# Gated outputs and decayed keys turned by DMA, with a reordered opening and sample norm

### What is the reference?

```python
def gla_mixer(h, s0, w_in, w_a_up, b_a_up, g_onorm, w_out):
    q, k, v, gate, a_low = split(h @ w_in)
    log_a = log_sigmoid(a_low @ w_a_up + b_a_up) / 16
    # per chunk: cum = cumsum(log_a)
    #   o = (masked q k^T with decay) v + (q * exp(cum)) state
    #   k_dec = k * exp(last - cum)
    #   state = exp(last) * state + k_dec^T v
    o = rmsnorm(o, g_onorm)
    return (o * silu(gate)) @ w_out, state

def cmlp_mixer(h, ...):
    u, v, gate = split(h @ w_in)
    v = layernorm(v)
    mixed = causal_w_spatial @ v + b_spatial      # in chunks of 128
    return (u * mixed * silu(gate)) @ w_out, v

def trunk(x, ...):
    x = x + gla_mixer(rmsnorm(x))
    x = x + cmlp_mixer(rmsnorm(x))
    return rmsnorm(x)
```

### What was edited?

The turns of the gated outputs (16 tiles and the sample) and of the decayed keys of tiles 4 to 16 become DMA transposes that ScalarE issues on its own queue, from SBUF to SBUF; the keys of tiles 0 to 3 stay on TensorE. VectorE's copies of them go, and TensorE waits for the DMA's semaphore. Around it the lists are reordered: the sums of squares of tiles 0 and 1 are folded by VectorE and those of 2 and 3 go unfolded to TensorE (the other way round before); the gates of tile 4 come ahead of the output projections of tiles 1 and 2; the gated output comes ahead of the state update in each stage; and in stage 12 the norm of the sample comes ahead of two weight casts. At the step into layer 2, the gated output of the last tile comes ahead of the layer norm. The last rows of a small weight arrive in one transfer in place of two.

```diff
 TensorE
         def gla_S(t):
-            pe.wait_ge(kdec_dve, t + 1)
+            if t < NPRO:
+                pe.wait_ge(kdec_dve, t + 1)
+            else:
+                pe.wait_ge(kdec_in, 16 * (t - NPRO + 1))
...
-        def gla_ogT(t):
-            fresh(pe, "ogT", t)
-            pe.wait_ge(og_dve, 4 * t)
-            transposes(banks_bf[bk("ogT", t)], og, 8).then_inc(ogT_pe, 1)
...
         def gla_out(t, j):
-            pe.wait_ge(ogT_dve, t)
+            pe.wait_ge(ogT_in, 16 * t)
...
-        gla_ogT(1)
         gla_out(1, 0)
         gla_out(1, 1)
-        gla_ogT(2)
+        h_rsum(5)
+        gla_g(4, 0)
+        gla_g(4, 1)
         gla_o(3)
+        gla_S(3)
         gla_out(2, 0)
         gla_out(2, 1)
-        gla_S(3)
         for s in range(NPRO, NT):
             if s > NPRO:
                 gla_alow(s)
                 gla_scores(s - 1)
-                gla_kdec(s - 1)
                 gla_v(s, 0)
                 gla_gate_up(s)
                 gla_o(s - 1)
+                gla_v(s, 1)
                 gla_S(s - 1)
-                gla_v(s, 1)
-            h_rsum(s + 1)
-            gla_g(s, 0)
-            gla_g(s, 1)
-            gla_ogT(s - 1)
-            if s == S1 + 1:
-                sample_ogT()
+            if s > NPRO:
+                h_rsum(s + 1)
+                gla_g(s, 0)
+                gla_g(s, 1)
...
 ScalarE
+        def gla_ogT(t):
+            act.wait_ge(og_dve, 4 * t)
+            if t > 1:
+                act.wait_ge(out_pe, 2 * (t - 1))
+            act.dma_start_transpose(out=ogT[:, :, :], in_=og).then_inc(ogT_in, 16)
+
+        def gla_kdec(t):
+            act.wait_ge(kd_dve, t + 1)
+            act.wait_ge(S_pe, t - 1)
+            act.dma_start_transpose(out=four(kdec), in_=flat(kdT)).then_inc(kdec_in, 16)
+
+        def sample_ogT():
+            act.wait_ge(ogs_dve, 4)
+            act.dma_start_transpose(out=ogT_s[:, :, :], in_=og_s).then_inc(ogTs_in, 16)
...
-            if s >= WB0:
+            if s > WB0:
                 cast_B(5 * (s - WB0) + 5)
             gla_gate(s, 0)
+            gla_ogT(s - 1)
             gla_gate(s, 1)
             exp_table(s - NPRO + 2)
-            if s >= WB0:
+            if s > WB0:
                 cast_B(5 * (s - WB0) + 7)
...
             if s == S1:
                 sample_rms()
+                cast_B(5)
+                cast_B(7)
+            gla_kdec(s)
         gla_rms(NT - 1)
         h_rs(NT + 1)
+        mlp_gate(0, 0)
+        gla_ogT(NT - 1)
+        mlp_gate(0, 1)
         cast_B(31)
         mlp_ws(0)
         h_square(NT + 2)
-        mlp_gate(0, 0)
-        mlp_gate(0, 1)
 VectorE
                 gla_scT(s - 1)
-                gla_kdec(s - 1)
                 gla_scan(s)
+                gla_og(s - 1)
                 gla_S(s - 1)
-            gla_og(s - 1)
             h_scale(s + 1)
-            gla_ogT(s - 1)
...
         mlp_stats(0, 0)
         mlp_stats(0, 1)
+        gla_og(NT - 1)
         mlp_ln(0)
+        cast_B(30)
         gla_S(NT - 1)
-        gla_og(NT - 1)
         h_scale(NT + 1)
-        cast_B(30)
         sample_vs()
-        gla_ogT(NT - 1)
         mlp_const(0)
+        mlp_const(1)
```

More of the change, by code:

```diff
@@ L81, in build @@
     alow_d = din("w_alow", [128, 128])
-    gwau_d = din("gla_w_a_up", [16, 512])
-    gbau_d = din("gla_b_a_up", [1, 512])
+    gwau_d = din("waug_rows", [17, 512])
     wB_d = din("w_cmlp", [32, 128, 1024])
@@ L279, in build @@
     x1_out = [sem("x1_out%d" % i) for i in range(NX)]
-    cst_in, vec_in, wau_in, bau_in, ws_in, alow_in = [sem(n) for n in (
-        "cst_in", "vec_in", "wau_in", "bau_in", "ws_in", "alow_in")]
+    cst_in, vec_in, wau_in, ws_in, alow_in = [sem(n) for n in (
+        "cst_in", "vec_in", "wau_in", "ws_in", "alow_in")]
     lng_in, lnb_in, bs_in = sem("lng_in"), sem("lnb_in"), [sem("bs_in0"), sem("bs_in1")]
@@ L305, in build @@
     q_pe, k_pe, qt_dve, kt_dve, kd_dve = [sem(n) for n in ("q_pe", "k_pe", "qt_dve", "kt_dve", "kd_dve")]
-    kr_pe, kdec_dve = sem("kr_pe"), sem("kdec_dve")
+    kr_pe, kdec_dve, kdec_in = sem("kr_pe"), sem("kdec_dve"), sem("kdec_in")
     sc_pe, sc_dve = sem("sc_pe"), sem("sc_dve")
@@ L309, in build @@
     rs4_act, og_dve = sem("rs4_act"), sem("og_dve")
-    ogT_pe, ogT_dve, out_pe, x1_dve = sem("ogT_pe"), sem("ogT_dve"), sem("out_pe"), sem("x1_dve")
+    ogT_in, out_pe, x1_dve = sem("ogT_in"), sem("out_pe"), sem("x1_dve")
     mask_dve, Sbf_act, Ss_pe, Ss_dve, oS_pe, oTs_act = [sem(n) for n in (
         "mask_dve", "Sbf_act", "Ss_pe", "Ss_dve", "oS_pe", "oTs_act")]
-    os_pe, rs4s_act, ogs_dve, ogTs_pe, ogTs_dve, outs_pe, x1s_dve = [sem(n) for n in (
-        "os_pe", "rs4s_act", "ogs_dve", "ogTs_pe", "ogTs_dve", "outs_pe", "x1s_dve")]
+    os_pe, rs4s_act, ogs_dve, ogTs_in, outs_pe, x1s_dve = [sem(n) for n in (
+        "os_pe", "rs4s_act", "ogs_dve", "ogTs_in", "outs_pe", "x1s_dve")]
     vv_pe, bn_dve, vn_dve, vs_dve, wsr_act = [sem(n) for n in ("vv_pe", "bn_dve", "vn_dve", "vs_dve", "wsr_act")]
@@ L345, in emptied @@
             "S": lambda: (S_dve, 4 * c + 2 * j + 2),
-            "ogT": lambda: (ogT_dve, t),
             "out": lambda: (x1_dve, 2 * c + j + 1),
@@ L350, in emptied @@
             "os": lambda: (ogs_dve, 2 * t + 2),
-            "ogTs": lambda: (ogTs_dve, 1),
             "outs": lambda: (x1s_dve, t + 1),
@@ L465, in h_rsum @@
             ps = fresh(pe, "rs", i)
-            if i < 2:
-                if i == 0:
-                    pe.wait_ge(init_pool, 6)
+            if i == 0:
+                pe.wait_ge(init_pool, 6)
+            if i in (2, 3):
                 pe.wait_ge(sqh_act, i + 1)
@@ L474, in h_rsum @@
                 return
-            if i < NPRO:
-                pe.wait_ge(add_dve, 3 * (i - 2) + 3)
+            if i < 2:
+                pe.wait_ge(add_dve, 3 * i + 3)
             else:
@@ L606, in sample_o @@
                 done.then_inc(os_pe, 1)
[L608 to L611, removed]
         def sample_out(j):
             ps = fresh(pe, "outs", j)
-            pe.wait_ge(ogTs_dve, 1)
+            pe.wait_ge(ogTs_in, 16)
             columns(ps, ogT_s, w_out_A[j]).then_inc(outs_pe, 1)
@@ L675, in _ @@
         gla_alow(1)
+        h_rsum(2)
         gla_gate_up(1)
-        h_rsum(2)
         gla_v(1, 0)
@@ L680, in _ @@
         gla_alow(2)
+        gla_v(2, 0)
         gla_gate_up(2)
-        gla_v(2, 0)
         gla_alow(3)
+        gla_v(3, 0)
         gla_gate_up(3)
-        gla_v(3, 0)
         gla_v(0, 1)
@@ L767, in _ @@
         gla_scores(NT - 1)
-        gla_kdec(NT - 1)
         mlp_v(0, 0)
@@ L772, in _ @@
         gla_S(NT - 1)
+        mlp_g(0, 0)
         h_rsum(NT + 1)
+        mlp_g(0, 1)
+        mlp_u(0, 0)
         mlp_const(0)
         mlp_const(1)
-        mlp_g(0, 0)
-        mlp_g(0, 1)
-        gla_ogT(NT - 1)
-        mlp_u(0, 0)
         mlp_u(0, 1)
@@ L1021, in gla_rms @@
             if c > 0:
-                act.wait_ge(ogT_pe, c)
+                act.wait_ge(ogT_in, 16 * c)
             for h in range(4):
@@ L1090, in _ @@
         act.dma_start(out=alow_st[:, :], in_=alow_d).then_inc(alow_in, 16)
-        act.dma_start(out=waug_st[0:16, :], in_=gwau_d).then_inc(wau_in, 16)
-        act.dma_start(out=waug_st[16:17, :], in_=gbau_d).then_inc(bau_in, 16)
+        act.dma_start(out=waug_st[0:17, :], in_=gwau_d).then_inc(wau_in, 16)
         act.wait_ge(init_pool, 5)
@@ L1103, in _ @@
         gla_v(0, 0)
+        h_rs(2)
         gla_softplus(1)
-        h_rs(2)
+        cast_A(5)
         gla_v(1, 0)
         h_rs(3)
+        gla_v(2, 0)
         gla_softplus(2)
-        cast_A(5)
-        gla_v(2, 0)
-        gla_softplus(3)
         gla_expq(0)
@@ L1114, in _ @@
         gla_v(3, 0)
+        gla_softplus(3)
+        cast_A(9)
         gla_v(0, 1)
-        cast_A(9)
         gla_expk(1)
@@ L1143, in _ @@
         gla_softplus(4)
-        gla_rms(2)
+        gla_ogT(1)
         gla_v(4, 0)
         gla_v(4, 1)
+        h_square(5)
+        gla_rms(2)
+        gla_ogT(2)
         for s in range(NPRO, NT):
-            h_square(s + 1)
+            if s > NPRO:
+                h_square(s + 1)
             if S0 <= s < S1:
                 sample_cast(2 * (s - S0))
+            if s == S1 + 1:
+                sample_ogT()
             if s > NPRO:
@@ L1222, in init @@
             dve.wait_ge(wau_in, 16)
-            dve.wait_ge(bau_in, 16)
             dve.tensor_copy(out=waug[0:17, :], in_=waug_st[0:17, :]).then_inc(init_dve, 1)
@@ L1252, in h_sum @@
                 if k > 0:
-                    dve.wait_ge(add_dve, 3 * (i - 2) + k)
+                    dve.wait_ge(add_dve, 3 * i + k)
                 dve.tensor_tensor(out=sq_buf(i)[:, 0:n], in0=sq_buf(i)[:, 0:n], in1=sq_buf(i)[:, n:2 * n],
@@ L1299, in gla_kt @@
             dve.wait_ge(ek_act, 2 * t + 2)
-            if t > 0:
+            if 0 < t <= NPRO:
                 dve.wait_ge(kr_pe, t)
+            elif t > NPRO:
+                dve.wait_ge(kdec_in, 16 * (t - NPRO))
```

(32 more changed lines are left out.)

### What does the profiler show before the change?

One profiled execution on the slowest core, in us unless ns is written; L12 is line 12 of the kernel. 1 busy time (PEld: TensorE's weight loads), 2 busy tenths in 40 slices (PEclk: granted clock), 3 DMA queues, 4 the chain that ended last, 5 costly groups with the idle time before them and its releaser, 6 DMA issues.

```text
span 662.3 us, 20381 instructions; the slowest of 8 cores (654.3 to 662.3 us)
## 1 busy us (share of the span) xinstructions
PE 605.8 (91%) x7434; PEld 478.5 (72%) x7434; DVE 421.3 (64%) x777; ACT 365.4 (55%) x724; POOL 277.1 (42%) x287
## 2 busy tenths in 40 slices
PE   3779977999999999969999679999999999999984
PEld 3438546776777777747777478888888888888874
DVE  2854755677666777537666674666666666666653
ACT  3454565386666677467777524444545555455441
POOL 2533923221232332246465223555565444455540
PEclk9889988799999999989999988999999999999997
DMA  8946753335555453464456832022222222221001
GB/s 237 329 162 202 226 170 129 115 136 180 195 186 173 186 192 128 162 202 159 150 191 216 290 109 93 34 65 66 66 65 66 65 66 66 73 82 74 33 35 64
DMA packets 25283, 90.04 MB, mean 136 GB/s; under 512 B 2897, under 2 KB 3537, under 8 KB 25186
## 3 DMA queue, kind: packets, MB, share of 16 engines
q1 hardware_dynamic: 24864, 88.62, 39.9%
q10 hardware_dynamic: 322, 0.12, 0.1%
HBM read 61.99 MB, written 26.74 MB: 134 GB/s over the span
## 4 chain that ended last, share of the span: by engine, by line
PE 86%; DVE 6%; issue 3%; ACT 2%; DMA 2%; POOL 0%; POOLq 0%; DVEq 0%; ACTq 0%; SPq 0%
PE ps L431 46%; PE ps L425 26%; PE ps L437 2%; PE ps L582 1%; PE ps L549 1%; PE ps L487 1%; PE ps L471 1%; PE ps L647 1%; PE ps L479 1%; PE ps L552 1%; PE ps L559 1%; DVE main L1254 1%; DVE main L1265 1%; DMA main<-x 1%; DMA main<-w_cmlp 1%
## 5 line engine op out<-in xcount | busy, mean ns | idle before, releaser
L431 PE MATMUL ps<-main 128*128 128x128 bf16 x5440 | 320.7, 221 | 11.1 <-ACT main L1005 3.6
L431 PEld LDWEIGHTS ps<-main 128*128 128x128 bf16 x5440 | 313.0, 99 | 14.6 <-issue 12.6
L425 PE MATMUL ps<-main 128*128 128x512 bf16 x816 | 194.1, 389 | 8.8 <-DVE main L1374 5.5
L425 PEld LDWEIGHTS ps<-main 128*128 128x128 bf16 x816 | 79.5, 100 | 96.0 <-issue 18.3
L1625 POOL TENSOR_TENSOR main<-main 128x512 f32<-128x512 f32 (+2 forms) x90 | 74.8, 831 | 88.7 <-ACT main L957 79.8
L1670 POOL TENSOR_TENSOR main<-main 128x512 f32<-128x512 f32 (+2 forms) x48 | 39.3, 820 | 106.7 <-ACT main L1079 102.1
L1005 ACT ACTIVATE main<-ps 128x512 bf16<-128x512 f32 x34 | 20.1, 595 | 67.7 <-PE ps L425 67.7
L963 ACT ACTIVATE main<-ps,main 128x128 f32<-128x128 f32 x34 | 12.4, 365 | 79.3 <-PE ps L479 73.1
L1265 DVE TENSOR_TENSOR main<-main 128x1024 bf16<-128x1024 f32 x34 | 49.5, 1455 | 4.7 <-PE ps L425 3.5
L1637 POOL TENSOR_TENSOR main<-main 128x512 f32<-128x512 f32 x17 | 18.1, 1064 | 79.4 <-DVE main L1283 68.5
L1662 POOL TENSOR_TENSOR main<-main 128x512 bf16<-128x512 f32 x34 | 42.4, 1269 | 15.4 <-DVE main L1434 15.3
(11 more groups left out here) (119 smaller groups left out, 786.2 us busy)
## 6 DMA issues: line engine op xcount, KB each, us to landing
main<-w_gla SPq DMA_DIRECT2D x32, 512.0 KB, 7.3
main<-w_cmlp SPq DMA_DIRECT2D x32, 512.0 KB, 5.6
main<-x SPq DMA_DIRECT2D x17, 512.0 KB, 6.9
y<-main SPq DMA_DIRECT2D x17, 512.0 KB, 4.8
main<-st SPq DMA_DIRECT2D x16, 512.0 KB, 5.2
x_kept<-main SPq DMA_DIRECT2D x16, 512.0 KB, 5.8
sts<-main SPq DMA_DIRECT2D x16, 512.0 KB, 3.3
main<-x_kept SPq DMA_DIRECT2D x16, 512.0 KB, 4.1
```

Of the source, the lines that this page charges most:

```text
L425: done = pe.matmul(ps[:, 0:512], lhsT=hT[:, kt, :], rhs=w3[:, kt, :], start=(kt == 0), stop=(kt == 7))
L431: done = pe.matmul(ps[:, n * 128:(n + 1) * 128], lhsT=w3[:, kt, n * 128:(n + 1) * 128], rhs=hT[:, kt, :], start=(kt == 0), stop=(kt == 7))
```

### What were the times without the change?

| | |
|---|---|
| median of 3 runs | 664.25 us (663.61 to 664.99) |
| profiled execution, time | 664.18 us |
| its span on the slowest core | 662.3 us (654.3 to 662.3 over the cores) |
| TensorE (PE) busy | 605.8 us, 91% |
| VectorE (DVE), ScalarE (ACT), GpSimd (POOL) busy | 64%, 55%, 42% |
| mean granted clock of TensorE | 0.966 |
| 85 to 125 us | PE busy 31.2 of 40 us, clock 0.79 |
| 125 to 250 us | PE busy all 125 us, clock 1.00, DMA 0.51 |
| 250 to 360 us | PE busy 103.7 of 110 us, clock 0.98 |
| 380 to 395 us | PE busy 13.3 of 15 us, clock 0.84 |

### What was predicted before the run?

TensorE was taken to bound the kernel. Gains of 27 to 28 us less 19 us of waits, with some loss of clock, were put at about 9 to 12 us net: 653 us, range 640 to 668.

### Did it help?

New time over old: 1.014, so slower.

The changed kernel took 679.23 us in the median of four executions (670.38 to 683.06) beside 663.93 us before. The ratio is 1.014 (95% interval 1.0102 to 1.0178), so 1.014 x 663.93 = 673 us: slower, where 653 us was forecast. The ratio leaves out two slow executions, one of them the profiled one (681.74 us, with cores 4 to 7 longer and at a lower clock), so what follows is read from cores 0 to 3, and where one core is shown it is core 1 unless said.

A forecast was written before the change was run, and what follows sets the result against it.

The forecast's parts named there:

- the bound: Whole kernel: TensorE busy 91% of the span, without a gap from 125 to 250 us, so work removed there is time removed.
- the opening: Opening sums, reordered: counted as a gain of 2 us.
- the price of a landing: Before each output projection: a transpose taken to land in 3.5 us, from landings of at least 2.9, median 4.1.
- the slack of a typical stage: Stage with sample work: first gate ends near 240.7, projection starts near 243.5, 0.5 earlier without turns: 2.3 us.
- 19 us of waits: TensorE waiting for landings: about 1.2 us in each of eight stages, about 3 us in each of the last three.
- a gain of 5 us: Stretch from 85 to 125 us, where TensorE idles 8.8 us at clock 0.79: should give about 5 us.
- The turns were counted at 12.5 us: TensorE work removed: gated outputs over 16 tiles and the sample about 9 us, thirteen turns of keys another 3.5.
- The two waits for the sample norm and the last gated output: Norm ahead of weight casts ends a 5.5 us wait, gated output ahead of layer norm most of 3.6; counted 8.
- 27 to 28 us: Whole kernel: all forecast gains together, from turns removed, the two waits, the 85 to 125 us stretch and opening sums.
- The forecast's other side: Transposes landing in 6 us cost 3.7 us in eight stages, 5.5 in three: 46 against 28, about 682 us; slower 0.22.

### Why was the prediction wrong?

**The main cause.** Putting the turns on the DMA made TensorE wait for transposes that share the DMA engines with 512 KB transfers, and their landing is set by that traffic. With every turn back on TensorE and the reordering kept, the kernel took 656.3 us (ratio to before 0.9869), against about 673 us with the DMA turns: they cost some 17 us. The largest piece on the four cores compared is one transpose. The first gated output, issued within a microsecond of four state loads, took 12.4 us to land on core 1, and TensorE waited 10.9 us there. In the mean of the four cores the stage of tile 4 took 49.5 us instead of 38.7 with the turns on TensorE. That is 10.8 of the 11.7 us by which these cores' end differs (664.1 and 652.4); the gains and losses of the other stages nearly cancel. With the state transfers cut to an eighth, the same transpose in the same place landed in 4.5 us and TensorE waited 3.05.

The Trainium skill, DMA: Bandwidth & Descriptors, "Issuing engines are not separate DMA queues", says that DMAs of all issuing engines run on the same 16 engines and interleave. The trace agrees: during the wait the profile has the DMA engines fully busy (a share of 1.01), and the transpose from ACT's queue took 12.4 us to land beside four loads from SP's queue that took 5.9 to 11.5 us.

**What held.** TensorE was the bound, and turns taken off it did shorten stages: where nothing landed late, a stage took 18.76 us instead of 19.29. The reordering gained, as forecast: 2.8 us of the opening (86.8 to 84.0 over all cores) against 2 counted, and 3.6 us in the stage of tile 4 with the turns on TensorE (42.1 to 38.6) against 5.

**The step that failed: the price of a landing.** The prediction took 3.5 us for every transpose of a gated output and laid it against the slack of a typical stage. Undisturbed they took 3.0 us, so the size was near enough for those. But one number for all was wrong: on core 1 they ranged from 3.0 to 12.4 us, by what the DMA engines had in hand. And the place was wrong. It counted 19 us of waits, 1.2 us in each of eight sample stages and 3 us in each of the last three; on core 1 all waits for gated outputs but the first came to 2.0 us. ACT's queue issued the transpose before the first gate had run (239.75 against 242.28 us in one stage), while the prediction let it wait for the gate. The stage of tile 4, in which four state loads are issued, was counted as a gain of 5 us and lost 7.6 (41.9 to 49.5).

**The step left out: the keys.** The prediction gave the keys' transposes no wait at all. On core 1 TensorE waited 21.3 us in total for them, in four waits. On core 0 those of the last stage were ready at 360.5 us, stood on ACT's list behind a cast that waited for weights, were issued at 370.4, and TensorE waited 12.9 us. With the gated outputs back on TensorE and only the keys left on the DMA, the kernel still took 1.0086 of the time before, losing in the stage of tile 12 (25.8 us instead of 19.8) and after the start of stage 16 (314.5 instead of 308.4). With the keys issued ahead of the casts that wait fell to 5.5 us, but the kernel still took 670 us, with an interval that overlaps that of the changed kernel. That the weight loads make these landings late is read from the traces; no run cut those loads.

**Terms that were mis-sized.** The turns were counted at 12.5 us, 0.81 in a stage. A stage without them was 0.53 us shorter; keys alone on the DMA saved 0.23 (19.06 against 19.29), gated outputs alone 0.30 (18.99). By these, 13 x 0.23 + 17 x 0.30 makes 8 us. Why a turn was worth less than its time on TensorE is not shown. The two waits for the sample norm and the last gated output were counted at 8 us: with the turns on TensorE the stage of tile 13 shortened by 2.3 us and the part from stage 16 on by 2.6, but the stage of tile 15 grew by 4.2 (means of all cores). In both tiles' stages TensorE now waited for GpSimd's sums of squares (4.3 and 3.4 us on one core). Why those sums came late was not tried. And the sum itself was a little off: 27 to 28 us less 19 leaves 8 to 9, or about 655 us, where the forecast said 9 to 12 and took 653.

**The forecast's other side**, a transpose that needs 6 us to land in each of eleven stages and so 682 us, had the right effect, TensorE waiting for late landings, but again one landing for all. In fact most gated outputs were quicker (4.2 us in the median on one core) and a few landings twice as long.

**What stays open.** The losses of gated outputs and keys do not add: the gated outputs alone on the DMA left the kernel at 667 us, the keys alone at 670. With the keys issued early and the state loads held back until the first gated output had landed, that one landed in 3.3 us, but the loads met the second, which took 9.6 us, and the kernel took 668 us. Part of the answer is that the slowest core sets the time, and late landings hit the cores unevenly. With all turns on TensorE the stage of tile 12 took 19.8 us on each of the eight cores; in this last kernel it took 19.1 to 25.1. Over the executions counted its cores ended at 658.0 us in the mean, 7.3 above the 650.7 with the turns on TensorE, and the slowest stood 8.2 us above that mean, against 4.1. That packets take turns on an engine fits the late landings; it was not shown directly.

### What carries over to other kernels?

Before work moves from a busy engine to the DMA, look up which large transfers are issued around each single use, and price the landing there, not by a median: here the same 256 KB took 3.0 us in one stage and 12.4 in another. A DMA result that TensorE needs within a few microseconds should not share the time with prefetches, and its issue should not stand on an in-order list behind an instruction that waits for some of them. Shifting one prefetch can just move the collision to the next transpose, so a reordering and a change of engine are best measured apart: here one gained 8.5 us and the other lost 17.

### What did the runs show of the hardware?

- The issue of a transpose held ACT's queue for 1.19 to 3.57 us (core 1), and the shortest landings took 3.0 us for 256 KB and 2.4 us for 128 KB.
- The transposes moved in small packets: ACT's queue went from 322 packets before to 25,330 after for 6.16 MB more, 246 bytes each, beside 24,864 packets of 88.62 MB on SP's queue, 3.6 KB each.
- The Trainium skill, Advanced Engine Details and Errata, "X-Bar Transpose (TRN2)", says that transpose DMAs are as fast as regular ones. No run here has both in the same size and traffic, so none shows it.
- A DMA issue on ACT's queue can come before activations that precede it on the list: 239.75 us for the transpose, 242.28 for the gate ahead of it.
- TensorE's granted clock was 0.57 in the long wait and 0.50, the level of 1.2 GHz, for the first 4 us of work behind it, then 1.00, that of 2.4 GHz. After a stretch of nine us in which TensorE was busy for 4.63 it fell again, to 0.53 from 124 to 130 us, with TensorE busy throughout. Core 0, busy 7.55 of the 12 us before, kept 1.00 there.
